# A merged 512-column product for 95 expert-up tiles per block, with the lower halves of odd tiles made on GpSimd

## What was changed

For tiles 0 to 94 of each block, the products of `t_hi` with `h_hi` and with `h_lo` become one product of 512 columns with `h_both`, 8 matmuls in place of 16; its two halves lie in one bank. ScalarE copies the second half to the arena ahead of the next rounding, VectorE adds the first half to it, and ScalarE applies Gelu in place, from SBUF to SBUF. The `lower` of each odd tile among the first 88 goes to GpSimd; VectorE waits for it and counts `lo_done` up with a memset of one column. The `lower` of the other tiles stands behind the step of ranking instead of ahead of it.

```diff
@@ -134,6 +134,12 @@
 RANK_KEYS, PAIRS, RANK_PAIRS, SOFT, LOOK_UP, CHOSEN = 0, 16, 18, 30, 31, 43
 STEPS = 44
 LATE = TT * STEPS + 7
+POOL_LOWERS = TT * STEPS // 2
+
+
+def by_pool(k):
+
+    return k % 2 == 1 and k < TT * STEPS
 SMALL = {"mix0": 64, "mix1": 128, "mix2": 144, "mix3": 176}
 NORMS_BEFORE = {"out0": 1, "out1": 3, "lout": 6, "wo": 8}
 HSPLIT = {"ffn0": 3, "ffn1": 6, "ffn2": 9, "ffn3": 13, "wo": 11}
@@ -242,8 +248,9 @@
         t_hi = sb("t_hi", [P, SPL, D], F32R)
         t_lo = sb("t_lo", [P, SPL, D], F32R)
         x = sb("x", [P, DC, T])
-        h_hi = sb("h_hi", [P, DC, T], F32R)
-        h_lo = sb("h_lo", [P, DC, T], F32R)
+        h_both = sb("h_both", [P, DC, 2, T], F32R)
+        h_hi, h_lo = h_both[:, :, 0, :], h_both[:, :, 1, :]
+        mark = sb("mark", [P, 1])
         par = sb("par", [P, NPAR])
         cst = sb("cst", [P, 4, P])
         mods = sb("mods", [P, 48])
@@ -397,6 +404,9 @@
         loaded = [sem(f"loaded{k}") for k in range(RAW)]
         hi_done = sem("hi_done")
         lo_done = sem("lo_done")
+        lo_by_pool = sem("lo_by_pool")
+        lifted = sem("lifted")
+        copied = sem("copied")
         tile_used = sem("tile_used")
         taken = sem("taken")
         par_in = sem("par_in")
@@ -598,6 +608,15 @@
                     tile = 8 * FOLD_ORDER[l][t // 8] + t % 8
                     pool.dma_start(fold_bufs[t % 2], w_tiles[first + tile]).then_inc(ada_in[t % 2], 16)
 
+            def lower_halves(l):
+
+                first = SEGS[f"u{l}"][0]
+                for k in range(1, TT * STEPS, 2):
+                    j = first + k
+                    pool.wait_ge(hi_done, j + 1)
+                    pool.tensor_tensor(t_lo[:, j % SPL, :], raw[:, j % RAW, :], t_hi[:, j % SPL, :].bitcast(F32),
+                                       ALU.subtract).then_inc(lo_by_pool, 1)
+
             def middle_hots(l):
 
                 n = T // 8
@@ -668,6 +687,7 @@
 
                 pool.wait_ge(h_split, DC * HSPLIT[f"ffn{l}"])
                 pool.dma_start(tk["keys"], keys_t[l]).then_inc(keys_in, 16)
+                lower_halves(l)
                 middle_hots(l)
                 if l < 3:
                     fetch_late(l + 1)
@@ -1099,23 +1119,28 @@
                 name = f"u{l}"
                 first = SEGS[name][0]
 
-                def gelu(k, i, b):
-                    act.activation(act_slot(k, i), by_quads(ps[:, b, 0:T]), ACT.Gelu).then_inc(taken, 1)
+                def gelu(k):
+                    act.wait_ge(taken, TAKEN[name] + k + 1)
+                    act.activation(act_slot(k, None), act_slot(k, None), ACT.Gelu).then_inc(lifted, 1)
 
                 for k in range(2, LATE + 2):
+                    if k == SC_SLOT + 2:
+                        seen(ranked)
+                    act.wait_ge(tile_used, first + k - 1)
+                    act.copy(act_slot(k - 2, None), by_quads(ps[:, (first + k) % 2, T:2 * T])).then_inc(copied, 1)
                     upper(first + k, first + k, None, name)
                     if k in (SOFT + 3, STEPS + SOFT + 3):
                         seen(sm_in)
                         act.activation(tk["e"][:, 2], tk["e"][:, 2], ACT.Exp).then_inc(sm_exp, 1)
-                    if k == SC_SLOT + 2:
-                        seen(ranked)
-                    gelu(k - 2, None, (first + k) % 2)
+                    if k > 2:
+                        gelu(k - 3)
                     if k in (SOFT + 2, STEPS + SOFT + 2):
                         act.preload_act_table(ACT.Exp)
                     if k == LATE - 1:
                         distances(l, 0)
                     elif k == LATE:
                         weights(l, 0)
+                gelu(LATE - 1)
                 tiles_and_hots(l)
                 name = f"v{l}"
                 first = SEGS[name][0]
@@ -1746,6 +1771,22 @@
                     return tts(eq, eq, two(idf, w, h).unsqueeze(2).broadcast_to(half_shape), ALU.mult)
                 return dve.tensor_reduce(e[:, w, h], eq, AX.X, ALU.add)
 
+            def sum_of_tile(l, k):
+
+                j = SEGS[f"u{l}"][0] + k
+                if k >= 2:
+                    dve.wait_ge(copied, LATE * l + k - 1)
+                    slot = act_slot(k - 2, None)
+                    tts(slot, by_quads(ps[:, j % 2, 0:T]), slot, ALU.add).then_inc(taken, 1)
+                if k and by_pool(k - 1):
+                    dve.wait_ge(lo_by_pool, POOL_LOWERS * l + k // 2)
+                    dve.memset(mark[:, :], 0.0).then_inc(lo_done, 1)
+
+            def lower_of_tile(l, k):
+
+                if not by_pool(k):
+                    lower(SEGS[f"u{l}"][0] + k, SEGS[f"u{l}"][0] + k, f"u{l}")
+
             def choose(l):
 
                 name = f"u{l}"
@@ -1760,7 +1801,7 @@
 
                 for tt in range(TT):
                     for k in range(STEPS):
-                        lower(first + STEPS * tt + k, first + STEPS * tt + k, name)
+                        sum_of_tile(l, STEPS * tt + k)
                         if k < PAIRS:
                             if k % 4 == 0:
                                 seen(score_out)
@@ -1801,9 +1842,11 @@
                             link(dve.reciprocal(tk["den"][:, 1, :], tk["den"][:, 0, :]))
                             tts(e[:, 2], e[:, 2], tk["den"][:, 1, :].unsqueeze(2).broadcast_to([P, HEADS, TOPK]),
                                 ALU.mult).then_inc(chosen, 1)
+                        lower_of_tile(l, STEPS * tt + k)
                 a = TT * STEPS
                 for k in range(a, a + 4):
-                    lower(first + k, first + k, name)
+                    sum_of_tile(l, k)
+                    lower_of_tile(l, k)
                 sel_out(1)
 
             def gates(l):
@@ -1842,13 +1885,15 @@
                         view, ALU.mult).then_inc(gated, 1)
 
                 for k in range(TT * STEPS + 4, LATE + 2):
-                    lower(first + k, first + k, name)
+                    sum_of_tile(l, k)
+                    lower_of_tile(l, k)
                     if k == TT * STEPS + 4:
                         dve.wait_ge(sel_ready, TT * (l + 1))
                         columns(0)
                     elif k == TT * STEPS + 5:
                         rows(0)
                 dve.wait_ge(ones_in, l + 1)
+                dve.wait_ge(lifted, LATE * (l + 1))
                 for k in range(LATE, KEYS - 1):
                     m = k - LATE
                     if m + 1 < GROUPS:
@@ -2000,6 +2045,28 @@
                     step(first, first, 0, None, True)
                     a = 1
                 in_loops(pe, name, a, b or count, step)
+
+            def merged(l, a, b):
+
+                name, first = f"u{l}", SEGS[f"u{l}"][0]
+
+                def step(n, j, k, i):
+                    pe.wait_ge(hi_done, n + 1)
+                    pe.wait_ge(taken, k + (TAKEN[name] - 1))
+                    hi = t_hi[:, j % SPL, :].rearrange("p (c m) -> p c m", c=DC)
+                    lo = t_lo[:, j % SPL, :].rearrange("p (c m) -> p c m", c=DC)
+                    for c in range(DC):
+                        mm(ps[:, j % 2, :], hi[:, c, :], h_both[:, c, :, :].rearrange("p a t -> p (a t)"),
+                           start=(c == 0), stop=False)
+                    if by_pool(j - first):
+                        at = POOL_LOWERS * l + (j - first) // 2 + 1
+                        pe.wait_ge(lo_by_pool, at if i is None else i * 2 + at)
+                    else:
+                        pe.wait_ge(lo_done, n + 1)
+                    for c in range(DC):
+                        ins = mm(ps[:, j % 2, 0:T], lo[:, c, :], h_hi[:, c, :], start=False, stop=(c == DC - 1))
+                    ins.then_inc(tile_used, 1)
+                in_loops(pe, name, a, b, step)
 
             def column_sums(src, bank, g):
 
@@ -2392,13 +2459,13 @@
                 marks = [(STEPS * tt + CHOSEN + 2, tt) for tt in range(TT)]
                 a = 0
                 for b, k in marks:
-                    products(f"u{l}", a, b)
+                    merged(l, a, b)
                     a = b
                     seen(chosen)
                     for w in range(3):
                         ins = pe.transpose(ps[:, 6 + k, w * P:(w + 1) * P], tk["e"][:, w].rearrange("p h k -> p (h k)"), ident)
                     ins.then_inc(chosen_t, 1)
-                products(f"u{l}", a, LATE)
+                merged(l, a, LATE)
 
                 def gate(m):
```

## What the kernel has to compute

```python
def peer_ffn(h, peer_q, peer_keys, peer_u, peer_v):          # 8 heads, 128 keys, top 16
    q = (h @ peer_q).reshape(B, S, PEER_HEADS, 2, PEER_HALF)
    scores = jnp.einsum('bshpd,hpkd->bshpk', q, peer_keys)
    s, i = lax.top_k(scores, PEER_TOPK)
    cand_s = s[..., 0, :, None] + s[..., 1, None, :]          # 16 x 16 pairs of each head
    top_s, sel = lax.top_k(cand_s, PEER_TOPK)
    gate = jax.nn.softmax(top_s)
    act = gelu(einsum('td,ted->te', hx, u_sel))               # u_sel: the 128 chosen rows of peer_u
    return einsum('te,ted->td', gate * act, v_sel)
```

## Baseline

| | |
|---|---|
| time, median of 3 (lowest to highest) | 4119.08 us (4117.72 to 4120.39) |
| the profiled execution: its time, its span | 4107.4 us, 4105.6 us |
| busy over the span: PE, DVE, ACT, POOL | 97%, 75%, 54%, 12% |
| mean granted TensorE clock | 0.986 |
| chain that ended last: PE, DVE, ACT | 90%, 5%, 3% |
| first block's expert-up tiles, 304 to 560 us: busy PE, DVE, ACT, POOL | 255.45, 220.86, 123.26, 0.00 us of 256, granted clock 1.00 |
| of it the first ranking, 304 to 345 us: busy PE, DVE, ACT | 40.90, 38.19, 19.05 us of 41 |
| the rounding to `t_hi` on ScalarE, line 687 | 1180 times, mean 1051 ns |
| Gelu out of PSUM, line 1103 | 380 times, median 378 ns |

### Its profile

How to read it: one execution, slowest core, us unless ns; L and a number is a source line. 1 busy time by engine, 2 the same in 40 slices (tenths; PEclk the granted TensorE clock), 3 DMA queues, 4 the chain that set the end, 5 groups by cost and what they waited for, 6 DMA issues and landing times.

```text
span 4105.6 us, 81925 instructions
## 1 busy us (share of the span) xinstructions
PE 3983.4 (97%) x30086; PEld 3681.1 (90%) x30086; DVE 3089.1 (75%) x5003; ACT 2217.6 (54%) x3923; POOL 497.7 (12%) x470
## 2 busy tenths in 40 slices
PE   6999999999999999999998999999999999999999
PEld 6889999888899999988888999998887799998887
DVE  7758989767565888976766688887775678797555
ACT  4244468545534546854456444874444544586454
POOL 0100035000010002510000000531000000152000
PEclk9999999999999999999999999999998999999999
DMA  8345543878514554377853555348883245534654
GB/s 294 115 139 182 182 158 114 271 246 288 175 49 139 173 180 164 114 255 244 290 178 105 179 180 182 129 165 294 285 289 121 88 168 180 178 119 150 193 192 157
DMA packets 203680, 749.42 MB, mean 183 GB/s; under 512 B 22704, under 2 KB 23856, under 8 KB 202192
## 3 DMA queue, kind: packets, MB, share of 16 engines
q1 hardware_dynamic: 178416, 646.51, 46.8%
q0 software_dynamic: 25056, 100.15, 7.7%
HBM read 745.52 MB, written 1.05 MB: 182 GB/s over the span
## 4 chain that ended last, share of the span: by engine, by line
PE 90%; DVE 5%; ACT 3%; DMA 1%; issue 1%; SPq 0%; DVEq 0%; ACTq 0%
PE ps L1986 15%; PE ps L1987 15%; PE ps L1993 14%; PE ps L2430 11%; PE ps L2437 11%; PE ps L2433 11%; PE ps L2413 6%; PE ps L2139 2%; ACT t_hi L687 1%; DMA raw<-w_tiles 1%; PE ps L2388 1%; PE ps L2279 1%; PE ps L2007 1%; DVE t_lo L1170 1%; DVE arena L1296 1%
## 5 line engine op out<-in xcount | busy, mean ns | idle before, releaser
L687 ACT CAST t_hi<-raw 128x1024 fp32r<-128x1024 f32 x1180 | 1239.3, 1051 | 1568.4 <-PE ps L1993 812.1
L1170 DVE TENSOR_TENSOR t_lo<-raw,t_hi 128x1024 fp32r<-128x1024 f32 x1180 | 1445.0, 1225 | 830.6 <-ACT t_hi L687 810.2
L1986 PE MATMUL ps<-h_hi,t_hi 128*128 128x256 f32 x5344 | 1348.1, 289 | 37.5 <-DVE h_lo L1302 16.7
L1987 PE MATMUL ps<-h_lo,t_hi 128*128 128x256 f32 x5344 | 1321.3, 284 | 0.0
L1986 PEld LDWEIGHTS ps<-h_hi,t_hi 128*128 128x128 f32 x5344 | 1030.8, 193 | 54.5 <-issue 33.4
L1987 PEld LDWEIGHTS ps<-h_lo,t_hi 128*128 128x128 f32 x5344 | 1032.8, 193 | 1.2 <-issue 1.0
L1993 PE MATMUL ps<-h_hi,t_lo 128*128 128x256 f32 x5240 | 735.7, 283 | 4.0 <-DVE t_lo L1170 4.0
L1993 PEld LDWEIGHTS ps<-h_hi,t_lo 128*128 128x128 f32 x5240 | 675.9, 192 | 4.9 <-DVE t_lo L1170 4.9
L2430 PE MATMUL ps<-t_hi,h_hi 128*128 128x512 f32 x2048 | 548.0, 389 | 5.4 <-DVE h_lo L1874 5.4
L2437 PE MATMUL ps<-t_lo,h_hi 128*128 128x512 f32 x2048 | 547.5, 389 | 1.0 <-DVE t_lo L1170 1.0
L2433 PE MATMUL ps<-t_hi,h_lo 128*128 128x512 f32 x2048 | 547.4, 389 | 0.0
(11 more groups left out here) (296 smaller groups left out, 3048.5 us busy)
## 6 DMA issues: line engine op xcount, KB each, us to landing
raw<-u_tiles SPq DMA_DIRECT2D x512, 512.0 KB, 3.2
raw<-v_tiles SPq DMA_DIRECT2D x512, 512.0 KB, 4.2
raw<-w_tiles SPq DMA_DIRECT2D x188, 512.0 KB, 3.3
oh<-w_tiles POOLq DMA_DIRECT2D x160, 512.0 KB, 4.7
arena<-w_tiles SPq DMA_DIRECT2D x16, 512.0 KB, 3.6
arena<-keys_t POOLq DMA_DIRECT2D x4, 1024.0 KB, 5.1
arena<-mla_w POOLq DMA_DIRECT2D x1, 4096.0 KB, 13.7
arena<-lora POOLq DMA_DIRECT2D x2, 1280.0 KB, 8.9
```

The costliest lines, as they stand in the source:

```text
L687: act.copy(t_hi[:, j % SPL, :], raw[:, j % RAW, :]).then_inc(hi_done, 1)
L1170: tts(t_lo[:, j % SPL, :], raw[:, j % RAW, :], t_hi[:, j % SPL, :].bitcast(F32), ALU.subtract).then_inc(lo_done, 1)
L1986: mm(o, hi[:, c, :], h_hi[:, c, :], start=(m == 0), stop=False)
L1987: mm(o, hi[:, c, :], h_lo[:, c, :], start=False, stop=False)
```

## Forecast, written ahead of the run

TensorE was taken to bound the expert-up tiles, with VectorE tight: 4119 us less 38 saved on TensorE plus 12 given back makes 4093 us, between 4079 and 4132.

## On the chip

Change in run time: -0.22%.

| | before | after |
|---|---|---|
| time, median (lowest to highest) | 4119.13 us (4116.38 to 4123.78) | 4111.65 us (4105.83 to 4117.30) |
| ratio after to before, 95% interval | | 0.9978 (0.9970 to 0.9986) |
| profiled execution: time, span | 4107.4, 4105.6 us | 4110.32, 4108.5 us |
| first merged tile to the first gate, four blocks | 279.7 us each | 277.3, 277.5, 277.6, 277.6 us |

A forecast was written before the change was run, and what follows sets the result against it.

The forecast's parts named there:

- I give back 12 us: Whole kernel: 12 us of the 38 saved are lost to late GpSimd lower halves, VectorE's chain and ScalarE's table loads.
- The saving on TensorE: Expert-up tiles: a merged tile takes 2.78 us, 0.10 less than 2.88; 38 us over 95 tiles in 4 blocks.
- fits by a hair: 128 key-ranking tiles: two tiles ask VectorE for 5.5 us against TensorE's 5.56; pairs and look-ups are lighter.
- GpSimd late by some tenths behind the look-ups: Odd tiles: GpSimd's lower half takes 1.9 to 2.7 us of about 2.9; behind 1.2 us look-ups perhaps tenths late.
- The way to the other side: 176 odd tiles: GpSimd over 3.4 us delays VectorE, costing TensorE 0.5 us each, 88 us; about 4169 us; slower given 0.16.

## Review

### Why the prediction was wrong in size

The forecast was 4093 us: a saving of 38 us on TensorE, of which 12 us are given back. Measured were 4111.65 us against 4119.13, a ratio of 0.9978 that is worth some 9 us. The direction was right, and so was the mechanism of the saving. The step that failed is the second term, "I give back 12 us": 24 us were given back. The largest part of them, 13 us, is a wait that the term did not have: GpSimd's fill at the end of the stretch blocks VectorE, and the change had queued the release of the PSUM bank behind what is blocked. VectorE's operations were counted by their durations, but not by what holds them. The 12 us themselves had no working behind them.

The "stretch" below is the part of a block from its first merged tile to its first gate, 95 merged tiles and an ordinary one: 279.7 us before, 277.5 us after.

**The saving on TensorE**, forecast as 0.10 us a tile: nearly right. A tile went from 2.88 to 2.79 us, because a merged matmul starts every 0.230 us and not every 0.2275. Over 380 tiles that is 33 us in place of 38.

**VectorE "fits by a hair"**: it fits, and with more room than that. The count was 5.5 us of work in 5.56 us for two tiles in the ranking of the keys. In the first ranking (304 to 345 us) VectorE was busy for 36.22 of 41 us, against 38.19 before, and these tiles run at 2.79 us. In the second ranking three of the 16 do not: the transposes of the choice lie at two, and in the third a copy of the choice stands on VectorE ahead of the lower half. With all lower halves back on VectorE most took 3.17 us and the kernel 4155.2 us, 36 us more than before the change. So the share that GpSimd takes over is what lets the merged product pay at all.

**GpSimd late by some tenths behind the look-ups**: right in size, but half of its path was missing. Six tiles per block took 2.95 to 3.45 us, since VectorE's two-input operations and GpSimd's lower halves hold each other up (1.22 us became 3.42, 2.40 became 3.4). Four of the six waited for GpSimd's lower half; the two longest waited for VectorE's own, held up behind a look-up that GpSimd blocked. Together they lose 2.6 us a block, 10 us in all, which would have filled most of the 12. With the look-ups replaced by one-input reductions of the same length the kernel took 4100.6 us, 11 us less. The two tiles with pair sums, at 3.3 us, look like the same (two-input sums of 1024 elements beside a lower half of 3.4 us), but no run isolated them. By the Trainium skill, SBUF — State Buffer, section Who interferes with whom, a VectorE instruction with two SBUF inputs contends with a GpSimd instruction that reads SBUF, and a reduction does not contend. The trace and that run agree with both.

**The missing wait, the fill; it is the main cause of the shortfall.** As the choice is done, GpSimd fills 128x8192 with ones for 6.95 us. VectorE's two scalar operations for the first gate, 0.6 us alone, stand for 5.3 us until it ends. The kernel before had that too (5.19 us), but paid 1.3 us for it: only a lower half stood behind them. The change put the freeing of the PSUM bank behind them. TensorE waited 2.7 us, and its next product ran at a granted clock of 0.54. These two tiles (92 and 93, counted from 0) together lose 4.5 us in each block, 2.9 in the first by the wait and 1.4 to 1.6 in the second by the clock. Two runs show the cause: with VectorE's first operations for the gates (one-hot columns and rows) moved behind the last sum the long tiles were gone and the kernel took 4102.3 us; with most of the fill left out it took 4094.1 us, 17.6 us less. A third bears it out in the profile: with the fill in 32 pieces, which made it 1.2 us longer, the first of the two tiles grew by 1.2 us. Of the 4.5 us the change is answerable for 3.3 (4.5 less the 1.3 of before), 13 us in four blocks. The blocked operations were to be read in the timeline of the kernel before, 5.19 us long; I had looked at VectorE in the ranking and among the later gates, and not at the last tiles of the stretch. The same section of the Trainium skill says that a VectorE instruction in a 2-port mode, which scalar operations can enter, contends with GpSimd, and that one with two inputs does not contend with a GpSimd instruction that only writes. The traces agree: beside the fill a lower half took 1.22 us as ever, and the scalar operations stood still.

The ledger of a block: 95 tiles gain 8.3 us; the fill takes 3.3 of them, the look-ups 2.6, the rest 0.2, and 2.2 us are left, 8.8 us in four blocks. The rest is what else is lost (pair sums, transposes, the copy of the choice, the first tile: 2.2 us) less what was lost before in tiles 0 to 2, 32, 33, 76, 77 and at the transposes (2.0 us); why tiles 1, 2, 32, 33, 76 and 77 got shorter was not tried. With the fill shortened and the look-ups in one input the kernel took 4083.0 us and the stretch 270.4 us. Of that, 268.2 us are 95 tiles of 2.793 us and one of 2.88, and the other 2.2 us are those small losses.

**The way to the other side** (GpSimd over 3.4 us in all 176 odd tiles): it did not come. GpSimd's median was 2.412 us, 132 of its 176 lower halves took under 2.45 us, and its 3.4 us were met only beside two-input work.

### What to carry to other kernels

When a change puts the freeing of a buffer into another engine's queue, look through the whole stretch for what already waits in that queue. Here VectorE's instructions that were stuck for 5 us cost 1.3 us before, as nothing urgent stood behind them, and 4.5 us once the bank's release did. On VectorE and GpSimd a duration holds only beside given company: read both timelines at once, and look for instructions that are several times their usual length. A wait of 2.7 us on TensorE cost about half as much again through the clock most times, so count the tile behind a stall too.

### What the runs showed of the hardware

- GpSimd's fill kept VectorE's scalar operations (128x128, fp32, SBUF to SBUF) out not for one instruction but for a row of 32 fills back to back: 6.53 us until the last one ended, against 5.29 us with one long fill. Cutting it up made the fill longer, 8.19 us in place of 6.95.
- A two-input VectorE operation and GpSimd's fill ran side by side at full speed (1.22 us beside 6.96 us).
- Issued 0.06 us behind GpSimd's two-input subtraction, VectorE's comparison with two SBUF inputs took 3.42 us in place of 1.22; it ended 1.08 us after GpSimd's 2.40 us were over.
- Behind a wait of 2.72 us, after some 260 us at full clock, eight matmuls of 512 columns took 3.24 us in place of 1.84, at a granted clock of 0.54. It came so in all four blocks of that execution; with the look-ups in one input the clock stayed at 1.00 in one block behind the same wait (2.71 us), and fell in the other three. Behind waits of 0.2 to 0.3 us in the look-ups no such fall is to be seen (the next product again took 1.84 us).
